# The mixer's depthwise convolution: TensorE's diagonal matmuls replaced by taps on ScalarE and VectorE

## The edit

The diagonal matrices, the padded bf16 copy and the matmuls on them are gone for the prompt tiles and the sample tile. ScalarE writes the last tap times the projection's bank, plus bias, to SBUF in f32; VectorE adds the three other taps from the same bank, shifted, and adds the halo's products to the first three columns; ScalarE applies SiLU from SBUF. The halo is kept in f32 by VectorE. The second tile's `dtc 0` moves into the weave; its `dtc 1` and the last `ssl` of the first tile move too.

```diff
-        XBCh = UNI[:, 5120:8210].rearrange("p (c t) -> p c t", c=6)
+        ACVB = sb("ACVB", [128, 3, 512])
+        ACV = [UNI[:, 5120 + 1024 * i:6144 + 1024 * i].bitcast(F32) for i in range(3)] + [ACVB[:, i, :] for i in range(3)]
...
-        CH = [sb("CH%d" % l, [128, 6, 3], BF16) for l in range(2)]
+        CH = [sb("CH%d" % l, [128, 6, 3]) for l in range(2)]
+        HV = sb("HV", [128, 6, 3])
+        HV1 = sb("HV1", [128, 6, 2])
+        HV2 = sb("HV2", [128, 6, 1])
...
-        DGX = sb("DGX", [128, 24, 128], BF16)
...
+                if q == 1:
+                    u.dtc(e, pi, l, t1, 0)
...
-                u.conv(e, pi, l, t1, 0)
-                u.conv(e, pi, l, t1, 1)
-                u.ssl(e, pi, l, t0, 3)
-                u.dtc(e, pi, l, t1, 0)
-                for c in range(2, 6):
+                for c in range(6):
                     u.conv(e, pi, l, t1, c)
                 for b in range(t1.nb):
                     u.zed(e, pi, l, t1, b)
+                    if b == 0:
+                        u.dtc(e, pi, l, t1, 1)
                     if b == 1:
-                        u.dtc(e, pi, l, t1, 1)
+                        u.ssl(e, pi, l, t0, 3)
...
-        def pe_conv(e, pi, l, t, c):
-            j = (pi, l, t.idx)
-            bank = take("cv", (j, c))
-            if c == 0:
-                e.wait_ge(*on("dgx", (pi, l)))
-                e.wait_ge(*on("halo", j))
-            e.wait_ge(*on("xbh", (j, c)))
-            for r_ in room(bank):
-                e.wait_ge(*r_)
-            for tap in range(4):
-                x = XBCS[:, c, :, tap:tap + 16] if t.sample else XBCh[:, c, tap:tap + 512]
-                mm = e.matmul(BK[bank][:, :t.NT], lhsT=DGX[:, c * 4 + tap, :], rhs=x, start=tap == 0, stop=tap == 3)
-            mm.then_inc(*fill(bank, "cv", (j, c)))
...
+        def acv(t, c):
+            return ACV[3 + c % 3][:, c // 3 * 64:c // 3 * 64 + 64] if t.sample else ACV[c]
...
-            e.copy(out=XBCh[:, c, 3:515], in_=bk("xb", (j, c))[:, :]).then_inc(*act("xbh", (j, c), fr("xb", (j, c))))
+            if t.idx == 1:
+                e.wait_ge(*on("xs", ((pi, l, 0), c)))
+            e.activation(out=ACV[c], in_=bk("xb", (j, c))[:, :], func=AF.Identity, scale=VEC[:, l, 67 + 4 * c:68 + 4 * c],
+                         bias=VEC[:, l, 88 + c:89 + c]).then_inc(*act("ctr", (j, c)))
...
-            e.activation(out=XS[t.sample][:, c, :t.NT], in_=bk("cv", (j, c))[:, :t.NT], func=AF.Silu, bias=VEC[:, l, 88 + c:89 + c]).then_inc(
-                *act("xs", (j, c), fr("cv", (j, c))))
+            e.activation(out=XS[t.sample][:, c, :t.NT], in_=acv(t, c), func=AF.Silu).then_inc(*act("xs", (j, c)))
...
         def dve_raw(e, pi, l, t, c):
             j = (pi, l, t.idx)
-            if t.idx == 1:
-                j0 = (pi, l, 0)
+            w = [VEC[:, l, 64 + 4 * c + k:65 + 4 * c + k] for k in range(4)]
+            a = acv(t, c)
+            if t.sample:
                 if c == 0:
-                    e.wait_ge(*on("cv", (j0, 5)))
-                    e.wait_ge(*on("chs", j0))
-                e.wait_ge(*on("xb", (j, c)))
-                e.tensor_copy(out=XBCh[:, c, 3:515], in_=bk("xb", (j, c))[:, :]).then_inc(*dve("xbh", (j, c), fr("xb", (j, c))))
+                    e.wait_ge(*on("halo", j))
+                    e.wait_ge(*on("xs", ((pi, l, 1), 5)))
+                e.wait_ge(*on("xbh", (j, c)))
+                a = a.rearrange("p (s w) -> p s w", s=4)
+                e.tensor_scalar(out=a, in0=XBCS[:, c, :, 3:19], scalar1=w[3], scalar2=VEC[:, l, 88 + c:89 + c],
+                                op0=ALU.mult, op1=ALU.add).then_inc(*dve("ctr", (j, c)))
+                if c == 0 and "cvo" in dve_seen:
+                    e.wait_ge(*on(*dve_seen["cvo"]))
+                dve_seen["cvo"] = "cso3", j
+                e.tensor_copy(out=CONVO[:, :, c, :],
+                              in_=bk("xb", (j, c))[:, 0:64].rearrange("p (s w) -> p s w", s=4)[:, :, 13:16]).then_inc(
+                    *dve("cvo", (j, c), fr("xb", (j, c))))
+                e.wait_ge(*on("ctr", (j, c)))
+                for k in (2, 1, 0):
+                    e.scalar_tensor_tensor(out=a, in0=XBCS[:, c, :, k:k + 16], scalar=w[k], in1=a, op0=ALU.mult,
+                                           op1=ALU.add).then_inc(*dve("cv" if k == 0 else "ct%d" % k, (j, c)))
+                    if k:
+                        e.wait_ge(*on("ct%d" % k, (j, c)))
+                return
+            x = bk("xb", (j, c))
+            if c == 0 and not t.first:
+                taps = VEC[:, l, 64:88].rearrange("p (c k) -> p c k", k=4)
+                e.wait_ge(*on("chs", (h_before(j), 5)))
+                if "hv" in dve_seen:
+                    e.wait_ge(*on("cv", (dve_seen["hv"], 5)))
+                dve_seen["hv"] = j
+                e.tensor_tensor(out=HV[:], in0=CH[l][:], in1=taps[:, :, 0:1].to_broadcast([128, 6, 3]), op=ALU.mult).then_inc(
+                    *dve("hv", j))
+                e.tensor_tensor(out=HV1[:], in0=CH[l][:, :, 1:3], in1=taps[:, :, 1:2].to_broadcast([128, 6, 2]), op=ALU.mult).then_inc(
+                    *dve("hv1", j))
+                e.tensor_tensor(out=HV2[:], in0=CH[l][:, :, 2:3], in1=taps[:, :, 2:3], op=ALU.mult).then_inc(*dve("hv2", j))
+                e.wait_ge(*on("hv1", j))
+                e.tensor_tensor(out=HV[:, :, 0:2], in0=HV[:, :, 0:2], in1=HV1[:], op=ALU.add).then_inc(*dve("hv3", j))
+                e.wait_ge(*on("hv3", j))
+                e.tensor_tensor(out=HV[:, :, 0:1], in0=HV[:, :, 0:1], in1=HV2[:], op=ALU.add).then_inc(*dve("hv4", j))
+            e.wait_ge(*on("ctr", (j, c)))
             if t.last:
                 if c == 0 and "cvo" in dve_seen:
                     e.wait_ge(*on(*dve_seen["cvo"]))
-                e.wait_ge(*on("xbh", (j, c)))
-                if t.sample:
-                    d_ = e.tensor_copy(out=CONVO[:, :, c, :],
-                                       in_=bk("xb", (j, c))[:, 0:64].rearrange("p (s w) -> p s w", s=4)[:, :, 13:16])
-                    dve_seen["cvo"] = "cso3", j
-                else:
-                    d_ = e.tensor_copy(out=CONVO[:, 0, c, :], in_=bk("xb", (j, c))[:, 509:512])
-                    dve_seen["cvo"] = "cso0", j
-                d_.then_inc(*dve("cvo", (j, c), fr("xb", (j, c))))
+                dve_seen["cvo"] = "cso0", j
+            for k in (2, 1, 0):
+                n = 3 - k
+                d_ = e.scalar_tensor_tensor(out=a[:, n:512], in0=x[:, 0:512 - n], scalar=w[k], in1=a[:, n:512], op0=ALU.mult, op1=ALU.add)
+                if k:
+                    d_.then_inc(*dve("ct%d" % k, (j, c)))
+                    if k == 2:
+                        if t.last:
+                            e.tensor_copy(out=CONVO[:, 0, c, :], in_=x[:, 509:512]).then_inc(*dve("cvo", (j, c)))
+                        else:
+                            if c == 0 and not t.first:
+                                e.wait_ge(*on("hv4", j))
+                            e.tensor_copy(out=CH[l][:, c, :], in_=x[:, 509:512]).then_inc(*dve("chs", (j, c)))
+                    e.wait_ge(*on("ct%d" % k, (j, c)))
+            if t.first:
+                d_.then_inc(*dve("cv", (j, c), fr("xb", (j, c))))
+                return
+            d_.then_inc(*dve("ct0", (j, c), fr("xb", (j, c))))
+            if c == 0:
+                e.wait_ge(*on("hv4", j))
+            e.wait_ge(*on("ct0", (j, c)))
+            e.tensor_tensor(out=a[:, 0:3], in0=a[:, 0:3], in1=HV[:, c, :], op=ALU.add).then_inc(*dve("cv", (j, c)))
...
-        def make_dgx(e, pi, l):
-            e.tensor_tensor(out=DGX[:], in0=IDB[:].unsqueeze(1).to_broadcast([128, 24, 128]),
-                            in1=VEC[:, l, 64:88].unsqueeze(2).to_broadcast([128, 24, 128]), op=ALU.mult).then_inc(
-                *pool("dgx", (pi, l)))
...
-        def pool_raw(e, pi, l, t, c):
-            j = (pi, l, t.idx)
-            if t.sample:
-                return
-            if c == 0:
-                if t.idx == 0:
-                    e.wait_ge(*(dn_end(stage_before(pi, l)) if stage_before(pi, l) else on("mod", (1, 47))))
-                if t.first:
-                    e.memset(XBCh[:, :, 0:3], 0.0).then_inc(*pool("halo", j))
-                else:
-                    if t.idx == 1:
-                        e.wait_ge(*on("cv", ((pi, l, 0), 5)))
-                    e.wait_ge(*on("chs", h_before(j)))
-                    e.tensor_copy(out=XBCh[:, :, 0:3], in_=CH[l][:]).then_inc(*pool("halo", j))
-            if c == 5 and not t.last:
-                e.wait_ge(*on("halo", j))
-                e.wait_ge(*on("xbh", (j, 5)))
-                e.tensor_copy(out=CH[l][:], in_=XBCh[:, :, 512:515]).then_inc(*pool("chs", j))
...
-                if f == 12 and nxt[0] < 4:
-                    e.wait_ge(*on("cv", ((pi, l, tiles[-1].idx), 5)))
-                    make_dgx(e, nxt[0], nxt[1])
```

(9 more changed lines are left out.)

## What the kernel has to compute

```python
def causal_dwconv(u, prev, w, b):
    K = w.shape[0]
    L = u.shape[1]
    up = jnp.concatenate([prev.astype(u.dtype), u], axis=1)
    y = b
    for k in range(K):
        y = y + up[:, k:k + L] * w[k]
    return y, up[:, up.shape[1] - (K - 1):]
...
    xbc, conv_new = causal_dwconv(xbc, conv_prev, conv_w, conv_b)
    xbc = jax.nn.silu(xbc)
```

## Where the time went without the edit

| | |
|---|---|
| device time, median of 3 | 3968.17 us (3961.27 to 3969.69) |
| profiled execution, its own time | 3968.11 us |
| span of its slowest core (core 5) | 3966.6 us |
| TensorE matmul busy | 3311.7 us, 83% |
| VectorE busy | 2162.6 us, 55% |
| ScalarE busy | 1672.5 us, 42% |
| GpSimd busy | 1087.5 us, 27% |
| mean granted TensorE clock, core 5 | 0.951 |
| chain that ended last | PE 58%, DVE 12%, DMA 12%, issue 9%, ACT 7%, POOL 1% |

### One profiled run, no edit

The page is one execution under the profiler, slowest core; times in us unless marked ns, Lnnn a source line. Parts: engine busy times, 40 slices in busy tenths (PEclk is TensorE's granted clock), DMA queues, the critical chain, the costliest instruction groups (busy, mean ns, idle before and its releaser), DMA issues.

```text
span 3966.6 us, 57316 instructions; the slowest of 8 cores (3926.0 to 3966.6 us)
## 1 busy us (share of the span) xinstructions
PE 3311.7 (83%) x17964; PEld 1477.4 (37%) x17964; DVE 2162.6 (55%) x3691; ACT 1672.5 (42%) x2497; POOL 1087.5 (27%) x1085
## 2 busy tenths in 40 slices
PE   0148999889978999989978999999977789897799
PEld 0123344334433344334433344434433334343344
DVE  1115655456625756456725655465624696645866
ACT  0036523563336523663336523662335442365423
POOL 1113333223303332223303332233302332223222
PEclk9998999999989999999989999999988899998999
DMA  9940553036341443036341443036340353302234
GB/s 161 134 57 9 89 88 56 1 54 105 63 103 24 83 81 56 2 56 105 63 104 22 81 83 55 1 62 105 67 106 3 61 91 62 50 3 54 41 64 96
DMA packets 128415, 258.28 MB, mean 65 GB/s; under 512 B 27520, under 2 KB 56064, under 8 KB 128128
## 3 DMA queue, kind: packets, MB, share of 16 engines
q0 software_dynamic: 96592, 214.81, 34.3%
q1 hardware_dynamic: 31536, 39.80, 3.4%
HBM read 449.43 MB, written 20.84 MB: 119 GB/s over the span
## 4 chain that ended last, share of the span: by engine, by line
PE 58%; DVE 12%; DMA 12%; issue 9%; ACT 7%; POOL 1%; DVEq 0%; ACTq 0%; SPq 0%; another core or an unknown queue 0%; POOLq 0%
PE pp L817 17%; PE pp L798 13%; PE pp L785 5%; DMA UNI<-wada 5%; PE pp L497 5%; DMA WUA<-wup 3%; DVE UN L1453 3%; DMA yT<-XT 2%; PE pp L521 2%; PE pp L512 2%; PE pp L545 2%; PE pp L484 2%; PE pp L722 2%; DVE ACS L1488 2%; DVE UN L1461 1%
## 5 line engine op out<-in xcount | busy, mean ns | idle before, releaser
L817 PE MATMUL pp<-HTB,WUA 128*128 128x512 bf16 x5632 | 1249.9, 380 | 73.6 <-DVE UN L1466 25.6
L817 PEld LDWEIGHTS pp<-HTB,WUA 128*128 128x128 bf16 x5632 | 541.4, 98 | 761.3 <-issue 142.8
L1118 ACT ACTIVATE UN<-pp,VEC 128x1024 f32<-128x1024 f32 x352 | 424.0, 1204 | 904.0 <-PE pp L817 903.9
L798 PE MATMUL pp<-UNI,WDA 128*128 128x512 bf16 (+1 forms) x3168 | 643.8, 366 | 75.0 <-DVE UN L1461 22.7
L1785 POOL TENSOR_TENSOR UNI<-UN 128x1024 bf16<-128x1024 f32 x176 | 413.8, 2351 | 902.8 <-ACT UN L1135 616.0
L1453 DVE SCALAR_TENSOR_TENSOR UN<-pp,VEC,UN 128x1023 f32<-128x1023 f32 x352 | 450.9, 1281 | 252.7 <-ACT UN L1118 248.4
L1461 DVE SCALAR_TENSOR_TENSOR UN<-pp,VEC,UN 128x1022 f32<-128x1022 f32 x352 | 451.1, 1282 | 14.4 <-DVE UN L1453 1.2
L798 PEld LDWEIGHTS pp<-UNI,WDA 128*128 128x128 bf16 x3168 | 289.2, 99 | 429.5 <-issue 115.3
L1521 DVE SCALAR_TENSOR_TENSOR XT<-pp,MOD,XT 128x512 f32<-128x512 f32 x256 | 188.2, 749 | 446.3 <-PE pp L798 446.3
L497 PE MATMUL pp<-HTB,WINA 128*128 128x512 bf16 (+1 forms) x864 | 229.0, 413 | 76.1 <-DVE HTB L1204 66.3
L915 ACT ACTIVATE HTB<-XT 128x512 bf16<-128x512 f32 x128 | 73.5, 620 | 479.8 <-DVE MOD L1618 229.7
(11 more groups left out here) (295 smaller groups left out, 3875.9 us busy)
## 6 DMA issues: line engine op xcount, KB each, us to landing
WUA<-wup POOLq DMA_DIRECT2D x176, 512.0 KB, 5.5
WDA<-wdn POOLq DMA_DIRECT2D x128, 352.0 KB, 5.3
WINA<-win POOLq DMA_DIRECT2D x64, 514.0 KB, 8.1
UNI<-wada POOLq DMA_DIRECT2D x24, 1024.0 KB, 13.3
XT<-xT SPq DMA_DIRECT2D x65, 256.0 KB, 4.9
WINA<-wout POOLq DMA_DIRECT2D x64, 256.0 KB, 8.1
yT<-XT SPq DMA_DIRECT2D x64, 256.0 KB, 4.3
HS<-hT SPq DMA_DIRECT2D x2, 512.0 KB, 4.7
```

The costliest lines, as they stand in the source:

```text
L798: mm = e.matmul(BK[bank][:, :t.NT], lhsT=WD[n % 3][:, fi, :], rhs=ACTT[:, fi, t.c0:t.c0 + t.NT], start=fi == 0, stop=fi == 10)
L817: mm = e.matmul(BK[two[ti]][:, :], lhsT=WU[f % 3][:, k, u * 128:(u + 1) * 128], rhs=HTB[:, k, ti * 512:(ti + 1) * 512], start=k == 0, stop ...
L1118: e.activation(out=ACC[f % 2][u], in_=PP[two][:], func=AF.Identity, scale=VEC[:, l, col:col + 1], bias=VEC[:, l, 226 + u * 22 + f:227 + u ...
```

## On the chip

The kernel now needs 0.96% more time.

| | before | after |
|---|---|---|
| device time | 3964.75 us (median of 4) | 4002.82 and 4003.87 us |
| ratio | | 1.0096, 95% interval 1.0072 to 1.0121 |
| profiled execution / span of its slowest core | 3968.11 / 3966.6 us | 4002.82 / 4001.2 us |
| TensorE matmul busy | 3311.7 us | 3274.8 us |
| VectorE busy | 2162.6 us | 2373.6 us |

A forecast was written before the change was run, and what follows sets the result against it. TensorE was taken to bound the mixer where the change acts, but never alone. Stages of -7 us (layer 0) and 0 (layer 1) gave -28 us over four passes: 3968 - 28 + 10 = 3950 us, 8 in 10 between 3895 and 4010.

The forecast's parts named there:

- TensorE's 90.9 us are nearly all on the path: On TensorE, the 384 large matmuls taken away, 90.9 us, lie nearly all on the path, about 5.7 us per tile.
- VectorE's price: On VectorE, 96 blocks get three dependent passes of about 0.75 us, 2.8 us a block, some 200 us more busy time.
- First tile, layer 0: Six blocks take about 17 us on VectorE, hidden while TensorE projects them and then the gate; 5 us gained.
- First tile, layer 1: Normalization lies between the blocks; VectorE ends some 25 us after its start, the first query projection waits for a bank; 2 us lost.
- The weave: Second tile's six woven blocks add 12 us to VectorE inside some 22 us, and banks come free late; 4 us lost.
- the handover: Second tile's convolution phase: its matmuls and, with the moved softplus, some 1.28 us table loads go; scan starts about 6 us sooner.
- The sample tile: The sample tile's small chained passes give back about 10 us of the gain.
- a way to the other side: Woven blocks hold VectorE and banks longer, matmuls after stalls run at lower clock; 7 us more a stage, 4006 us; slower 0.33.

## Afterwards

### Why the prediction was wrong

The change took the convolution's diagonal matmuls from TensorE and gave each of 96 blocks three dependent passes on VectorE. The forecast was 3950 us, 18 us faster; measured was a ratio of 1.0096, 38 us slower than the kernel before. The main cause is VectorE's time at the two places where its in-order queue has other work that TensorE needs: in the second tile, whose projections are woven into the first tile's scan and attention, and in the first tile of layer 1. With two of the three passes left out in the second tile alone the kernel took 3932 and 3934 us, and with two left out in layer 1's first tile alone 3951 and 3957 us, against 4003 us (some 7 and 11 us of the differences are an earlier start).

- "TensorE's 90.9 us are nearly all on the path": wrong. The kernel before, with three of four diagonal matmuls left out, was 14 us faster (ratio 0.9964, interval 0.9935 to 0.9993), where 68 us of matmuls were gone. In the first tile 3.3 us a stage came back of their 4.3 us; in the second tile ScalarE's chain of SiLU, softplus and table loads ends last, and TensorE only waits longer.
- VectorE's price, 0.75 us a pass and 2.8 us a block with copies and waits, some 200 us more busy time in all: right. Measured were 0.748 us, 2.67 us and 211 us.
- First tile, layer 0, 5 us gained because the blocks hide behind projection and gate: right, 4.7 us.
- First tile, layer 1, 2 us lost: too small, 5.1 us. VectorE's row of taps and normalization was sized well (25 us, measured 24.9 us), but the price was taken at the bank alone, as a wait of the first query projection. Behind it stand the softplus work and ScalarE's queue, which in its order waits for every block's taps before the gate and the query path; on one core TensorE waited 2.1, 3.0 and 5.6 us, and behind the last wait it ran at half the clock (on another core granted 0.50, eight matmuls in 3.60 us instead of 1.89 us). With the bank freed early and the passes kept, these waits became one of 10.3 us on the same core, and the time stayed (4003 us). Moving the normalization behind the blocks gave 1.6 us a stage.
- The weave (the first tile's scan and attention with the second tile's projections between them, up to the last query projection), 4 us lost: the step that failed most, as it was sized at less than half: measured were 9.8 us in each of eight stages, which is 46 us over the forecast. The forecast knew that 12 us went onto VectorE in some 22 us, and priced it as banks that come free late. But TensorE needs VectorE's short copies for each step of the scan, and these stood behind blocks of 2.67 us; in a stage of layer 1 the copies of the scan's second step, with three blocks ahead of them in the queue, kept TensorE waiting 3.7 us. About a third of the 9.8 us is not waiting: the same matmuls ran 3 us longer in the weave, at a granted clock of 0.52 behind that wait. With the moved softplus work put back where it was, the weave was 2 us shorter, so about 7.7 us are the convolution's and 2 us the moves'.
- The second tile's scan starts 6 us sooner behind the last query projection (the handover): right in size, 5.4 us, but by only one of the two reasons given, the diagonal matmuls gone and the table loads saved by the moved softplus work. With the second tile's softplus work and the first tile's last `ssl` put back where they had been, and no diagonal matmul left, it took 19.6 us, as before the change (19.9 us); the whole kernel then took 4030 us, 1.3% more than the kernel before.
- The sample tile, 10 us lost: right as a sum; in the two stages that hold it the handover is 0.7 us shorter where in the others it is 5.4 us shorter, twice 4.7 us. No run isolates its passes.

Summed as the prediction summed, a layer-0 stage is -4.7 + 9.8 - 5.4 = -0.3 us and a layer-1 stage 5.1 + 9.7 - 5.4 = +9.4 us, where -7 and 0 were forecast. The prediction named a way to the other side, at 4006 us, and gave 0.33 to any slower outcome: woven blocks that hold VectorE and the banks longer, with matmuls at the lower clock behind each stall. VectorE and the clock were right, the banks were not, since freeing them early changed nothing. That 4006 us lies so near the measured time is partly luck: it put 56 us more into the weave, where 46 us fell, and 12 us fell in layer 1's first tile.

The Trainium skill, "VectorE: DVE Perf Modes", Rules for kernel authors, advises to keep down the number of chained VectorE operations and not that of semaphores, since each operation ends with the pipeline's flush. The runs agree on the number: leaving out operations brought the time back. They left out the waits with them, so they do not tell the two apart, and the waits have a price here: a dependent pass started 0.85 to 0.87 us behind the start of one of 0.75 us, an independent copy 0.67 us.

### What to carry to other kernels

Work taken from a busy engine is worth only what the next wait leaves of it: leave it out of the kernel before, without its replacement, and time that, before the replacement is written. Work given to an engine that is half idle costs by where it stands in its in-order queue: count how long the short instruction that the bottleneck waits for is held up, not the engine's idle time. A wait on a PSUM bank may be only where a delay is met first; here freeing the bank moved the wait and saved nothing.

### What the runs showed of the hardware

Tiny VectorE operations on two SBUF tensors are not tiny beside GpSimd. In the weave, the halo's products of 18 and 6 elements took 1.03 and 1.01 us, and in the first tile of the same stage, with GpSimd idle, 0.17 and 0.16 us (changed kernel, core 7; VectorE, then GpSimd):

```profile
1599.52 0.17 DVE L1232 TENSOR_TENSOR HV<-CH,VEC 128x18 f32<-128x18 f32 x1
...
1650.37 1.03 DVE L1232 TENSOR_TENSOR HV<-CH,VEC 128x18 f32<-128x18 f32 x1
1651.32 0.16 DVE L1234 TENSOR_TENSOR HV<-CH,VEC 128x12 f32<-128x12 f32 x1
1651.40 1.01 DVE L1236 TENSOR_TENSOR HV<-CH,VEC 128x6 f32<-128x6 f32 x1
```

```profile
1650.33 1.04 POOL L1727 TENSOR_TENSOR XD<-XB,TVB 128x512 bf16<-128x512 bf16 x1 [73.67 <-DVE UNI L1372]
1651.33 1.06 POOL L1729 TENSOR_TENSOR WDA<-XB,DTW 128x512 bf16<-128x512 bf16 x1
```

Each ends about when GpSimd's operation ends; the two took 1.7 us more together than in the first tile. No run isolates it. The Trainium skill, "GPSIMD Engine Reference", Specifications, says that GpSimd shares its SBUF interfaces with VectorE and contends with VectorE instructions that have two SBUF inputs; these rows agree.
